# Two places modulo 512 bytes for the normed activations, and a ring moved by 64 bytes

### What is the reference?

```python
x = x + 0.5 * rms_norm(swiglu(rms_norm(x, g[FFN1_PRE]), ffn_w_in[l, 0], ffn_w_out[l, 0]), g[FFN1_POST])
u = rms_norm(x, g[MIX_PRE])
proj = u @ w_in[l]                       # 1024 -> 3072 columns, for three mixers
...
x = x + rms_norm(y @ w_out[l], g[MIX_POST])
x = x + rms_norm(memory_cross_attn(rms_norm(x, g[XA_PRE]), rms_norm(mem, g[XA_MEM]), xa_wq[l], xa_wkv[l], xa_wo[l]), g[XA_POST])
x = x + 0.5 * rms_norm(swiglu(rms_norm(x, g[FFN2_PRE]), ffn_w_in[l, 1], ffn_w_out[l, 1]), g[FFN2_POST])
```

### What does the change do?

`uH` and `uL` become two views each of a store that is some bytes larger. `uHf` and `uLf` lie at 448 modulo 512 and serve the normed activations of both FFNs and the output products of the cross attention. `uH` and `uL` lie at 0 and serve the mixer and the queries of the cross attention. The ring `hs` begins 64 bytes further. Nothing else of the program is changed; the tiles behind the two stores lie at the same places modulo 512 as before, since the stores grow by 64 + 448 bytes together.

```diff
+PIECE = 16
...
-        uH = sb("uH", [P, DT, T], F32R)
-        uL = sb("uL", [P, DT, T], F32R)
+        high_store = sb("high_store", [P, DT * T + PIECE], F32R)
+        low_store = sb("low_store", [P, DT * T + 7 * PIECE], F32R)
+        uHf, uH = (high_store[:, c:c + DT * T].rearrange("p (k n) -> p k n", k=DT) for c in (0, PIECE))
+        uL, uLf = (low_store[:, c:c + DT * T].rearrange("p (k n) -> p k n", k=DT) for c in (0, 7 * PIECE))
...
-        hs = place([("below_hs", [P, FT * T], F32), ("hs", [P, RING, 2, T], F32R)])["hs"]
+        hs = place([("below_hs", [P, FT * T + PIECE], F32), ("hs", [P, RING, 2, T], F32R)])["hs"]
...
+        def normed(b):
+
+            return (uHf, uLf) if b % 4 in (0, 3) else (uH, uL)
...
             def first_units(u0, b, between=lambda j: None):
+                vH, vL = normed(b)
...
-                            e.matmul(bank[j][:, n], wh[u % RING][:, w], uH[:, k, n], start=half + k == 0, stop=False)
+                            e.matmul(bank[j][:, n], wh[u % RING][:, w], vH[:, k, n], start=half + k == 0, stop=False)
...
-                factor_product(base, 0, uH[:, 0:4, lo], uL[:, 0:4, lo], bank[0][:, lo])
+                factor_product(base, 0, uHf[:, 0:4, lo], uLf[:, 0:4, lo], bank[0][:, lo])
...
-                first_out_units(L * UNITS + U_XO, DT, u_of, ul_of, L, "cross", GROUPS - 1)
-                out_units(L * UNITS + U_XO, DT, u_of, ul_of, 4 * L + 3, lambda j: None, 2)
+                first_out_units(L * UNITS + U_XO, DT, x_of, xl_of, L, "cross", GROUPS - 1)
+                out_units(L * UNITS + U_XO, DT, x_of, xl_of, 4 * L + 3, lambda j: None, 2)
...
-                e.activation(columns_of(uH, i), by_k(pair[i][:]), ACT.Copy).then_inc(uh_ready, 1)
+                e.activation(columns_of(normed(b)[0], i), by_k(pair[i][:]), ACT.Copy).then_inc(uh_ready, 1)
```

More of the change, by code:

```diff
@@ L435, in ul_of, with x_of, xl_of @@
                 return uL[:, k, :]
+            def x_of(k):
+                return uHf[:, k, :]
+            def xl_of(k):
+                return uLf[:, k, :]
             def turn(b, i):
@@ L455, in first_units @@
                             w = slice(k * P, k * P + P)
-                            e.matmul(bank[j][:, n], wh[u % RING][:, w], uH[:, k, n], start=half + k == 0, stop=False)
-                            e.matmul(bank[j][:, n], wh[u % RING][:, w], uL[:, k, n], start=False, stop=False)
-                            mm = e.matmul(bank[j][:, n], wl[u % RING][:, w], uH[:, k, n], start=False,
+                            e.matmul(bank[j][:, n], wh[u % RING][:, w], vH[:, k, n], start=half + k == 0, stop=False)
+                            e.matmul(bank[j][:, n], wh[u % RING][:, w], vL[:, k, n], start=False, stop=False)
+                            mm = e.matmul(bank[j][:, n], wl[u % RING][:, w], vH[:, k, n], start=False,
                                           stop=half == 1 and k == DT - 1)
@@ L519, in group @@
                 e.wait_ge(low_a, n + 1)
-                factor_product(base, 0, uH[:, 0:4, lo], uL[:, 0:4, lo], bank[0][:, lo])
+                factor_product(base, 0, uHf[:, 0:4, lo], uLf[:, 0:4, lo], bank[0][:, lo])
                 if not begins:
                     e.wait_ge(c11_ready, n)
-                factor_product(base, 1, uH[:, 4:8, lo], uL[:, 4:8, lo], bank[1][:, lo])
+                factor_product(base, 1, uHf[:, 4:8, lo], uLf[:, 4:8, lo], bank[1][:, lo])
                 e.wait_ge(low_s12, n + 1)
@@ L539, in group @@
                     e.wait_ge(c_ready, n)
-                factor_product(base, 5, uH[:, 4:8, hi], uL[:, 4:8, hi], bank[3][:, lo])
+                factor_product(base, 5, uHf[:, 4:8, hi], uLf[:, 4:8, hi], bank[3][:, lo])
                 e.wait_ge(low_d, n + 1)
@@ L1069, in attention @@
                         if kind == "X":
-                            dst, src = x_out(uH, g - GR_X), turned(bank, g).rearrange("p (c n) -> p c n", c=4)
+                            dst, src = x_out(uHf, g - GR_X), turned(bank, g).rearrange("p (c n) -> p c n", c=4)
                             e.activation(dst, src, ACT.Copy).then_inc(oh_ready, 1)
@@ L1281, in u_low @@
                 e.wait_ge(uh_ready, b * NT + i + 1)
-                e.tensor_tensor(columns_of(uL, i), by_k(pair[i][:]), columns_of(uH, i).bitcast(F32),
+                vH, vL = normed(b)
+                e.tensor_tensor(columns_of(vL, i), by_k(pair[i][:]), columns_of(vH, i).bitcast(F32),
                                 ALU.subtract).then_inc(u_ready, 1)
@@ L1538, in attention @@
                             e.wait_ge(oh_ready, L * 32 + (24 + g - GR_X + 1))
-                            e.tensor_tensor(x_out(uL, g - GR_X), b[:].rearrange("p (c n) -> p c n", c=4),
-                                            x_out(uH, g - GR_X).bitcast(F32), ALU.subtract).then_inc(o_split, 1)
+                            e.tensor_tensor(x_out(uLf, g - GR_X), b[:].rearrange("p (c n) -> p c n", c=4),
+                                            x_out(uHf, g - GR_X).bitcast(F32), ALU.subtract).then_inc(o_split, 1)
                         else:
```

### Where does the old version spend its time?

How to read it: one execution, slowest core, us unless ns; L and a number is a source line. 1 busy time by engine, 2 the same in 40 slices (tenths; PEclk the granted TensorE clock), 3 DMA queues, 4 the chain that set the end, 5 groups by cost and what they waited for, 6 DMA issues and landing times.

```text
span 2325.6 us, 38259 instructions
## 1 busy us (share of the span) xinstructions
PE 2295.1 (99%) x15046; PEld 2056.9 (88%) x15046; DVE 1577.4 (68%) x2191; ACT 1064.5 (46%) x1765; POOL 109.3 (5%) x185
## 2 busy tenths in 40 slices
PE   7999999999999999999999999999999999999998
PEld 7999888777888899998899998887778888999987
DVE  7999437645365499994399993476464654999833
ACT  5445335227454364443364443352284544644522
POOL 0000000610000000000000000007000000000000
PEclk9999999999999999999999999999999999999999
DMA  4333323240234133323233333232402341333332
GB/s 140 110 113 123 117 82 136 73 142 25 73 110 145 55 110 109 108 99 109 82 111 108 108 102 110 79 136 73 147 19 73 118 145 46 113 115 108 117 92 81
DMA packets 66225, 236.00 MB, mean 101 GB/s; under 512 B 8882, under 2 KB 10632, under 8 KB 65600
## 3 DMA queue, kind: packets, MB, share of 16 engines
q1 hardware_dynamic: 57600, 209.74, 27.1%
q0 software_dynamic: 8224, 24.12, 3.2%
q10 hardware_dynamic: 288, 0.59, 0.1%
HBM read 232.29 MB, written 2.12 MB: 101 GB/s over the span
## 4 chain that ended last, share of the span: by engine, by line
PE 95%; ACT 2%; DVE 2%; issue 1%; DMA 1%; DVEq 0%; SPq 0%; ACTq 0%
PE bank L399 14%; PE bank L403 14%; PE bank L401 14%; PE bank L506 11%; PE bank L504 11%; PE bank L505 11%; PE bank L653 4%; PE bank L456 2%; PE bank L458 2%; PE bank L457 2%; PE bank L628 2%; PE bank L724 1%; PE bank L441 1%; PE bank L613 1%; PE bank L589 1%
## 5 line engine op out<-in xcount | busy, mean ns | idle before, releaser
L313 DVE TENSOR_TENSOR wl<-raw,wh 128x1024 fp32r<-128x1024 f32 x232 | 301.9, 1301 | 371.9 <-ACT wh L308 371.2
L308 ACT ACTIVATE wh<-raw 128x1024 fp32r<-128x1024 f32 x232 | 245.0, 1056 | 492.5 <-PE bank L403 412.1
L399 PE MATMUL bank<-wh,hs 128*128 128x512 f32 x704 | 278.5, 396 | 0.0
L403 PE MATMUL bank<-wh,hs 128*128 128x512 f32 x704 | 276.1, 392 | 0.0
L401 PE MATMUL bank<-wl,hs 128*128 128x512 f32 x704 | 273.6, 389 | 0.0
L504 PE MATMUL bank<-uH,wh 128*128 128x256 f32 x960 | 268.0, 279 | 0.0
L506 PE MATMUL bank<-uH,wl 128*128 128x256 f32 x960 | 267.8, 279 | 0.0
L505 PE MATMUL bank<-uL,wh 128*128 128x256 f32 x960 | 267.8, 279 | 0.0
L1367 DVE TENSOR_TENSOR wl<-S,wh 128x1024 fp32r<-128x1024 f32 x160 | 194.5, 1216 | 0.0
L506 PEld LDWEIGHTS bank<-uH,wl 128*128 128x128 f32 x960 | 181.3, 189 | 0.0
L505 PEld LDWEIGHTS bank<-uL,wh 128*128 128x128 f32 x960 | 181.3, 189 | 0.0
(11 more groups left out here) (273 smaller groups left out, 5866.3 us busy)
## 6 DMA issues: line engine op xcount, KB each, us to landing
raw<-in_w_proj SPq DMA_DIRECT2D x128, 512.0 KB, 3.5
raw<-in_w_first SPq DMA_DIRECT2D x96, 512.0 KB, 3.6
raw<-in_w_second SPq DMA_DIRECT2D x88, 512.0 KB, 3.4
side<-in_w_first SPq DMA_DIRECT2D x40, 512.0 KB, 3.5
raw_value<-in_w_first SPq DMA_DIRECT2D x40, 512.0 KB, 4.2
gain_rows<-in_grow POOLq DMA_DIRECT2D x15, 512.0 KB, 5.2
strip<-bias_of_distance POOLq DMA_DIRECT2D x2, 2688.0 KB, 13.7
strip<-in_rpb POOLq DMA_DIRECT2D x96, 24.0 KB, 2.2
```

The costliest lines, as they stand in the source:

```text
L308: e.activation(wh[u % RING][:], raw[u % RAWS][:], ACT.Copy).then_inc(high_ready, 1)
L313: e.tensor_tensor(wl[u % RING][:], raw[u % RAWS][:], wh[u % RING][:].bitcast(F32), ALU.subtract).then_inc(split_ready, 1)
L399: e.matmul(b[:, c], still_h, hi[:, c], start=first and c.start == 0, stop=False)
L403: mm = e.matmul(b[:, c], still_l, hi[:, c], start=False, stop=last and c.stop == n)
```

### What were the times without the change?

| what | value |
|---|---|
| time, median of 3 runs | 2326.91 us (2317.97 to 2331.06) |
| profiled execution, own time | 2327.44 us |
| its span | 2325.6 us |
| granted TensorE clock, mean | 0.999 |
| TensorE products (PE) busy | 2295.1 us, 99%, 15046 matmuls |
| weight loads (PEld) busy | 2056.9 us, 88% |
| VectorE (DVE) busy | 1577.4 us, 68% |
| ScalarE (ACT) busy | 1064.5 us, 46% |
| chain that ended last | PE 95%, ACT 2%, DVE 2%, issue 1%, DMA 1% |

### What was predicted before the run?

The prediction took TensorE, busy 99% of the span, to bound the kernel. 3648 moved 512-column products returning 5 ns each were to save 18 us, giving 2309 us, with a range from 2272 to 2334.

### Faster or slower?

Change in run time: -0.32%.

The changed kernel takes 2322.85 us (median of 22 runs, 2309.77 to 2324.38) against 2328.98 us for the kernel before (2317.97 to 2333.86): 6.1 us less, and over all the runs a ratio of 0.9968, 95% interval 0.9957 to 0.9979. The time falls by about a third of a per cent, on the side that was forecast and by a third to 40% of the 18 us that were forecast. Step against step the change saves 8 to 9 us (highest 2332.6 to 2323.4, middle 2325.1 to 2317.2); the medians differ by less because the changed kernel has 16 of its 22 times on its highest step and the kernel before 11.

A forecast was written before the change was run, and what follows sets the result against it.

The forecast's parts named there:

- the side that was forecast: Whole kernel: faster by over 0.5% at a chance of 0.52, against 0.31 for within 0.5%.
- the 18 us that were forecast: 3648 moved 512-column products (FFN second products, units, mixer outputs): 5 ns returned on each, 18 us.
- What bounds: TensorE, busy 99% of the span with 95% of the chain of waits: product savings come off the end almost whole.
- The bound on the gain: Products from `hs` and `uH`: 2496 x 15.6 + 1152 x 18.9 ns, 60.7 us at most; about 0.3 returned.
- excess: 512-column products: 15.6 to 18.9 ns each above 213.3 ns, as stream and weight load read the same memory at once.
- The prediction's own doubt: Attention scores from `kCh` and `qCl`, already at equal places modulo 512, last 393 ns, as `hs` products do with 396.
- equal places: Operand starts moved from 448 to 0 modulo 512, counted from the weight tiles; estimated to return 5 ns a product.
- The strongest way to the other side: Load and stream collide at equal places: 3648 + 768 products take 4 ns more, about 2345 us; slower by over 0.5%: 0.17.

The follow-up runs named there:

- the three kernels with one pace: Kernel before with weight tiles moved 448 bytes, 2350.16 us; with everything behind the weights moved 64 bytes, 2350.13; the latter with the change's operands put back to 448, 2358.96.

### Why the direction was right and the size was not

The main cause of the outcome: the 512-column products that the change moves fell from a pitch (the time from one product's start to the next) of 228.9 ns (the FFN's second products, with the ring of hidden values held still) and 232.2 ns (units, which stream the normed activations) to 226.7 ns and no further. That is 4.3 + 6.5 + 0.7 = 11.5 us in the trace, the 0.7 from the output products, and the 768 products of 256 columns that moved along took back 2.7. With the two-paced loops of the FFNs held at one pace, the same change was worth 8.83 us, 2358.96 against 2350.13.

**What bounds.** The prediction said that TensorE sets the end and that what a product saves comes off it almost whole. This held: -10.5 us summed over the products, -10.5 us in the span.

**The bound on the gain: the step that failed.** The prediction took 512 columns at 2.4 GHz, 213.3 ns, as the floor, called the 15.6 to 18.9 ns above it an excess that stream and weight load cause each other, 60.7 us in all, and took 0.3 of it, 5 ns a product, without a row that gives this share. The moved 512-column products stop at 226.7 ns, with the activations at a distance of 0 and of 256 bytes from the weights alike; 13.4 ns a product of that "excess" came back at no place that was tried. With 64 still columns instead of 128 (half the rows of those sums left out) the load shortened from 188 to 134 ns and the pitch rose to 230.0 ns in the one execution taken, so the length of the load does not seem to be their source either; the source stays open. What these places could return was 2.2 ns for the ring and 5.5 for the units; the changed kernel got nearly all of it, an average of 11.5 us / 3648 = 3.2 ns. The sum also put the moved 256-column products at nothing, and they cost 2.7 us.

The floor stood in the trace of the kernel before. The prediction read the first of the three kinds of ring products, 396 ns; the other two are

```profile
L403 PE MATMUL bank<-wh,hs 128*128 128x512 f32 x704 | 276.1, 392 | 0.0
L401 PE MATMUL bank<-wl,hs 128*128 128x512 f32 x704 | 273.6, 389 | 0.0
```

and 389 or 390 ns is what all three last after the change. From start to start the three took 232, 229 and 226 ns (medians), so one of them was at the floor already. The prediction's own doubt, attention scores that lie at equal places and last 393 ns against 396, gave 3 ns, about the right size, but by luck: the scores use 64 rows and run two at a time, and the ring's products went below them, to 390.

The page "TensorE: Matmul & The Clock Gate" of the Trainium skill, section "Back-to-back issue gap", has 518 cycles (216 ns) for 512 columns, as the gap of an isolated matmul. The back-to-back stream of this case, with a weight load before each product, does not come down to that: its 226.7 ns are 544 cycles at the granted 2.4 GHz.

**The mechanism.** That the distance between still and moving operand modulo 512 bytes counts was right: with the weights moved instead of the activations, the products took the same 390 and 396 ns. That equal places are what helps was too narrow, as 256 bytes did as well; of the three distances measured 448 was the bad one for 512 columns. Distance is not all of it: at 448 one of the three kinds of ring products ran at 226 ns, and which one it was changed from FFN to FFN in the kernel that had the ring at 448 and its loops at one pace. Why is not shown.

The Trainium skill's page "SBUF — State Buffer", section "Who interferes with whom", gives TensorE one read port for the moving operand and an independent one for the weights. Here the two are not free of each other: with the weights alone moved, a unit's median pitch went from 233 to 227 ns.

**The strongest way to the other side.** The prediction's case for a slower kernel had load and stream collide at equal places, 4 ns on every moved product, 2345 us. The 512-column products did the reverse. For 256 columns the loss is there, whatever its cause: with all operands at equal places they took 120 ns instead of 113 to 118, and the kernel 2350 us; 256 bytes apart those that were moved there took 120 ns too. The change keeps most of them away from there, and only the 768 first products of the mixer and the queries paid, 2.7 us.

**Not foreseen.** The FFNs' 256-column loops run at one of two paces, 9.52 or 9.89 us a group, 7.4 us an FFN. The change does not touch their operands' distance, but with the ring alone moved three FFNs instead of two ran at the longer pace, and 4.3 us saved became a ratio of 1.0008. The ten times of that kernel lie within 2.2 us, and the changed kernel has 16 of 22 times on its highest step where the kernel before has 11 of 22: the longer pace seems to have become more frequent, which fits medians that differ by only 6.1 us where two executions with equal paces differ by 10.5. That a step in the times of one kernel is one more FFN at the longer pace is inferred: the profiled executions fit, and the three kernels with one pace spread over 0.5 to 1.3 us in four executions each, where the kernel before spreads over 16 in 22. What picks the pace was not found.

### What carries over to other kernels?

Where every product of TensorE is back to back, read the floor of its pitch from the best product of that shape in the trace, not from columns over clock, before calling the rest recoverable. Distances of operands modulo 512 bytes were worth a few ns a product here, with opposite signs for 512 and for 256 columns, so try them by shape. Before timing an effect of a third of a per cent, count the products in equal windows of each loop in both traces: a loop with two paces can hide it, and a variant that pins the pace shows it.

### What did the runs show of the hardware?

- Back to back, 512 fp32r columns take 226.7 ns at best and 256 take 113.3 (9.52 us / 84), 544 and 272 cycles at 2.4 GHz, 17/16 of a cycle per column; no stretch of such products was quicker in any of the seven kernels with the full still operand.
- The 256-column products ran at 113.3, 117.7 or 120.0 ns, with PE 100% busy and the clock at 1.00 each time. In the FFNs' factor groups the first two occur at a distance of 448 bytes, and from an FFN's third group on the pace never changed; at distance 0 only the third occurs, and the first units 256 bytes away have it too.
- A weight load of half the columns lasts 134 ns instead of 188, and did not shorten the pitch of a 512-column stream (230.0 ns, one execution).
- Of three kinds of 512-column products, all at a distance of 448 bytes and back to back, one had a pitch of 226 ns, one 229 and one 232.
